# First feed-forward as seven block products per tile, residual stream stored beside it, additions on VectorE

## What was changed

The first feed-forward makes tiles 3 to 21 in seven block products each, like the second; tiles 0 to 2 stay ordinary. The down product of tiles 0 and 1 is copied to its accumulator (`Y`) instead of added to zeros. The blocks T2 and T3 take the memory of the residual stream `H`, so `H` is written to DRAM (`h1_kept`) ahead of it and read back during the last tile. The additions to `H` ahead of the first feed-forward and ahead of the first gated embedding, half of which GpSimd made, are all on VectorE, as are the raw T blocks, their low parts, and the sums of weight blocks. In the second feed-forward the first block product is copied to a room of its own (`f2_part1`), so its copy waits for the bank read of the tile before (`z`) instead of that tile's convolution, and the third block product's copy waits for the convolution. Cut to its core:

```diff
-FAST = (1,)
+FAST_FROM = (3, 2)
+FAST_SKIPS = ((5, 9, 13), ())
...
-        self.part5 = at("wino_part5", [P, HALF], 4096 * 51 + 1984)
+        self.part5 = [at("f1_part5", [P, HALF], 4096 * 51 + 1984), at("f2_part5", [P, HALF], 4096 * 51 + 2048)]
+        self.f2_part1 = at("f2_part1", [P, HALF], 4096 * 51)
...
+        self.h1_kept = dram("h1_kept", (KT, P, T)).ap()
...
-        for i in range(3) if k == 0 else range(k + 2, min(k + 3, KT)):
+        for i in range(2) if k == 0 else range(k + 1, min(k + 2, KT)):
             self.dve_scale_y(tag, i, gain)
-            if i % 2:
-                dve.wait_ge(*self.s("y_scaled").at(tag, i))
-                dve.tensor_tensor(self.H[:, i, :], self.H[:, i, :], self.Y[:, i, :], ALU.add).then_inc(
-                    *self.s("h_added_odd").up(tag, i))
-
-    def pool_add(self, tag):
-        pool = self.nc.gpsimd
-        for k in range(0, KT, 2):
-            pool.wait_ge(*self.s("y_scaled").at(tag, k))
-            pool.tensor_tensor(self.H[:, k, :], self.H[:, k, :], self.Y[:, k, :], ALU.add).then_inc(
-                *self.s("h_added").up(tag, k))
-
-    def act_wait_added(self, tag, k):
-        if k % 2:
-            self.nc.scalar.wait_ge(*self.s("h_added_odd").at(tag, k))
-        else:
-            self.nc.scalar.wait_ge(*self.s("h_added").at(tag, k))
...
+            if t % 2 == 0 and t < FF_TILES - 2:
+                downs[t // 2 - 1] = at
                 at += 2
-                if t % 2 == 0 and t < FF_TILES - 2:
-                    downs[t // 2 - 1] = at
-                    at += 2
-            downs[FF_TILES // 2 - 2], downs[FF_TILES // 2 - 1] = at, at + 2
-            return gates, ups, downs
...
-        for n in FAST:
+        for n, begin in enumerate(FAST_FROM):
             base = (U_FF1, U_FF2)[n]
             gates, ups, downs = self.ff_units(n)
             slots = []
             for t in range(2, FF_TILES):
-                slots += [("P", t, j) for j in range(len(WINO))]
+                if t >= begin:
+                    slots += [("P", t, j) for j in range(len(WINO))]
...
+        self.part1 = [self.f_raw[0][:, 0:HALF], self.f2_part1[:]]
+        at = {"T1": (52, 53, 49, 50), "T2": (9, 10, 11, 12), "T3": (13, 14, 15, 16)}
+        for x, (a, b, c, d) in at.items():
+            self.t_hi[0, x] = pairs(*(tile(f"f1_{x}_hi{i}", k, dt=F32R) for i, k in enumerate((a, b))))
+            self.t_lo[0, x] = pairs(*(tile(f"f1_{x}_lo{i}", k, dt=F32R) for i, k in enumerate((c, d))))
+        for i, x in enumerate(("T1", "T3", "T2", "T4")):
+            self.t_raw[0, x] = pairs(self.Y[:, 2 * i, :], self.Y[:, 2 * i + 1, :])
...
+        if n == 0 and i == 0:
+            for k in range(4):
+                dve.wait_ge(*self.s("f_made").at(n, ("T1", "T3", "T2", "T4")[c // 2], k))
+            dve.tensor_copy(Y[:, c, :], self.pair(p)).then_inc(*self.dve_frees(p, tag, "down", i, c))
+            return
...
+        for t in range(2, FAST_FROM[n]):
+            pg, pu = self.ff_pairs(t)
+            self.pe_product(gates[t], pg, U)
+            self.pe_product(ups[t], pu, U)
...
-        if j == 0:
+        if j == 0 and t > FAST_FROM[n]:
+            act.wait_ge(*(self.s("f_bank_read").at("z", n, t - 1) if n else self.ff_raw_free(n, t)))
+        elif j == 0:
             act.wait_ge(*self.ff_raw_free(n, t))
-        if j == 1 and t > 2:
+        if j == 2 and n:
+            act.wait_ge(*self.ff_raw_free(n, t))
+        if j == 1 and t > FAST_FROM[n]:
             act.wait_ge(*self.s("f_up_rows").at("sum", n, t - 1))
         if j == 4:
             act.wait_ge(*self.s("f_al").at(n, t - 1))
-        dst = {0: raw[:, 0:HALF], 1: self.part5[:], 2: raw[:, HALF:T], 4: up[:, 0:HALF]}[j]
+        dst = {0: self.part1[n], 1: self.part5[n][:], 2: raw[:, HALF:T], 4: up[:, 0:HALF]}[j]
...
-                    dve.tensor_tensor(raw[:, lo], raw[:, lo], self.PS[:, banks[2], :], ALU.add).then_inc(
+                    dve.tensor_tensor(raw[:, lo], self.part1[n], self.PS[:, banks[2], :], ALU.add).then_inc(
...
+        if n == 0 and c >= 0:
+            act.wait_ge(*self.dve_freed(self.ff_fast_pair(i, c), tag, "down", i, c))
+            if c == 0:
+                act.wait_ge(*self.s("f_al").at(n, FF_TILES - 1))
+            if c >= 2:
+                act.wait_ge(*self.s("sq_added").at("f1 out", max(c - 2, 1)))
+            act.activation((self.f_gate[0], self.f_prod[0])[c % 2][:], self.Y[:, c, :], ACT.Square).then_inc(
+                *self.s("sq").up("f1 out", c))
...
+        for k in range(4):
+            self.act_ff_early_operands(0, k)
         self.act_split(U_FF1 + 2)
         for k in range(KT):
             self.act_square("f1", k, [self.f_gate[0][:], self.f_prod[0][:]])
...
             self.dve_part("f1", k, self.uf[0], self.H[:, k, :], gain[:, k:k + 1])
             if k == 0:
                 self.dve_split(U_FF1 + 1)
+        for k in range(4):
+            self.dve_ff_difference(0, k)
...
+            if t == 0:
+                self.act_ff_ah0(n)
+            if n == 0 and t == 0:
+                self.act_split(gates[2])
+                self.act_ff_highs(n, ("T2", "T3"))
+            elif n == 0 and t == 1:
+                self.act_split(ups[2])
...
+            if n == 0:
+                for k in range(4):
+                    self.dve_ff_low(n, ("T1", "T3", "T2")[t], k)
...
-    def pool_ffn1(self):
-        pool = self.nc.gpsimd
-        self.pool_add("f1")
-        for k in range(KT):
-            if k % 2:
-                pool.wait_ge(*self.s("h_added_odd").at("f1", k))
-            elif k == 0:
-                pool.wait_ge(*self.s("h_added").at("f1", KT - 2))
-            pool.memset(self.Y[:, k, :], 0.0).then_inc(*self.s("y_zeroed").up(k))
...
-        for g in range(base + RING, base + 66 + RING):
+        sp, base, at = self.nc.sync, (U_FF1, U_FF2)[n], self.slot_at[n]
+        for k in range(KT if n == 0 else 0):
+            sp.wait_ge(*self.s("h_added").at("f1", k))
+            sp.dma_start(self.h1_kept[k], self.H[:, k, :]).then_inc(*self.d("h_stored").up("f1", k))
+        for g in range(base + (RING + 2, RING)[n], base + 66 + RING):
             self.sp_load(g)
-            if n == 0 and g == base + 67:
+            if n == 0 and g == base + 64:
+                for k in range(KT):
+                    if k % 4 == 0:
+                        sp.wait_ge(*self.s("f_slot").at(n, at["P", FF_TILES - 1, 2 + k // 2]))
+                    sp.dma_start(self.H[:, k, :], self.h1_kept[k]).then_inc(*self.d(f"tile_in{k}").up("h1 back"))
...
-        self.pool_ffn1()
-        self.pool_add("p1")
...
```

More of the change, by code:

```diff
@@ L1432, in ff_units @@
         gates, ups, downs = {0: base, 1: base + 2}, {0: base + 1, 1: base + 3}, {}
[L1433 to L1436, removed]
-                at += 2
-                if t % 2 == 0 and t < FF_TILES - 2:
-                    downs[t // 2 - 1] = at
-                    at += 2
-            downs[FF_TILES // 2 - 2], downs[FF_TILES // 2 - 1] = at, at + 2
-            return gates, ups, downs
[L1443 to L1450, removed]
+        at = base + 4
+        for t in range(2, FF_TILES):
+            gates[t], ups[t] = at, at + 1
+            at += 2
+            if t % 2 == 0 and t < FF_TILES - 2:
+                downs[t // 2 - 1] = at
+                at += 2
+        downs[FF_TILES // 2 - 2], downs[FF_TILES // 2 - 1] = at, at + 2
         return gates, ups, downs
@@ L1470, in ff_plan @@
             for x, (kind, a, b) in enumerate(slots):
+                if kind == "P" and b == 0 and a in FAST_SKIPS[n]:
+                    blocks.append(("skip", a, *blocks[-6][2:]))
                 if kind == "P":
@@ L1485, in ff_plan @@
             for m, block in enumerate(blocks):
+                if block[0] == "skip":
+                    continue
                 step = max(block[2] - AHEAD, blocks[m - 6][3] + 1 if m >= 6 else -1, -1)
                 made.setdefault(step, []).append(m)
[L1488 to L1491, removed]
+            for g in range(base + 66, base + 66 + RING):
+                self.split_after[g] = n, max(block[3] for m, block in enumerate(blocks) if self.ff_room(n, m)[0] == g % RING)
             self.slots[n], self.slot_at[n], self.wblocks[n], self.need[n], self.made[n] = slots, at, blocks, need, made
@@ L1506, in ff_operands @@
         self.t_raw[1, "T4"] = pairs(*(tile(f"f2_T4_raw{i}", k) for i, k in enumerate((43, 45))))
-        for n in FAST:
+        self.part1 = [self.f_raw[0][:, 0:HALF], self.f2_part1[:]]
[5 more added lines that the diff above has]
+            self.t_raw[0, x] = pairs(self.Y[:, 2 * i, :], self.Y[:, 2 * i + 1, :])
+        for n in range(2):
             self.t_hi[n, "T4"], self.t_lo[n, "T4"] = ([part[:, k, HALF:T] for k in range(4)] for part in self.uf[n])
@@ L1552, in act_ff_block @@
             base = (U_FF1, U_FF2)[n]
-            act.wait_ge(*self.s("w_used").at(max(g0 for g0 in range(base, base + 4) if g0 % RING == room)))
```

(197 more changed lines are left out.)

75 lines of the change are left out of this document (15 added, 60 removed).

## The program it belongs to

```python
u = rmsnorm(h, ffn_pre_norm[i])
gate, up = jnp.split(u @ w_gate_up[i], [D_FF], axis=-1)      # D_FF = 2816
y = (jax.nn.silu(gate) * up) @ w_down[i]
h = h + rmsnorm(y, ffn_post_norm[i])
h = h + (p[i] @ ple_proj[i]) * jax.nn.sigmoid(h @ ple_gate[i])
...
def conv_ffn(h, w_gate, w_up, conv_w, conv_b, w_down):        # the second layer's
    g = h @ w_gate
    ...                                                       # causal convolution of g over 3 tokens
    return (jax.nn.silu(conv) * (h @ w_up)) @ w_down
```

## The kernel as it stood

| | |
|---|---|
| median of the runs | 3055.89 us |
| the profiled execution: its own time / its span | 3048.86 / 3047.6 us |
| mean granted TensorE clock | 0.976 of full speed |
| TensorE (PE) busy | 2908.8 us, 95% |
| VectorE (DVE) busy | 1718.1 us, 56% |
| ScalarE (ACT) busy | 1110.7 us, 36% |
| GpSimd (POOL) busy | 104.4 us, 3% |

### Its profile

How to read it: one execution, slowest core, us unless ns; L and a number is a source line. 1 busy time by engine, 2 the same in 40 slices (tenths; PEclk the granted TensorE clock), 3 DMA queues, 4 the chain that set the end, 5 groups by cost and what they waited for, 6 DMA issues and landing times.

```text
span 3047.6 us, 35579 instructions
## 1 busy us (share of the span) xinstructions
PE 2908.8 (95%) x14540; PEld 2429.9 (80%) x14540; DVE 1718.1 (56%) x2306; ACT 1110.7 (36%) x1597; POOL 104.4 (3%) x60
## 2 busy tenths in 40 slices
PE   8999999999999999999999977899999999999999
PEld 6888878887788888888778856788887888888887
DVE  4257667626444444345742267677457677767774
ACT  3144456534211111112431155776433333333342
POOL 0012210022000000000100000000000000000000
PEclk9999999999999999999999989888999999999999
DMA  4111220132111111111121100000211111111122
GB/s 166 49 35 56 77 95 3 36 98 103 53 45 53 45 54 44 54 44 62 42 97 56 42 15 10 22 1 1 90 42 35 55 56 56 42 56 56 49 97 83
DMA packets 45809, 165.61 MB, mean 54 GB/s; under 512 B 5424, under 2 KB 5936, under 8 KB 45648
## 3 DMA queue, kind: packets, MB, share of 16 engines
q1 hardware_dynamic: 45648, 163.34, 16.4%
HBM read 142.09 MB, written 21.23 MB: 54 GB/s over the span
## 4 chain that ended last, share of the span: by engine, by line
PE 83%; DVE 11%; ACT 3%; issue 2%; DMA 0%; SPq 0%; DVEq 0%; ACTq 0%
PE PS L292 18%; PE PS L294 18%; PE PS L296 18%; PE PS L1609 3%; PE PS L1611 3%; PE PS L1610 3%; PE PS L495 2%; PE PS L494 2%; PE PS L496 2%; PE PS L1195 2%; PE PS L717 2%; PE PS L3185 1%; PE PS L1165 1%; PE PS L1180 1%; DVE H L2857 1%
## 5 line engine op out<-in xcount | busy, mean ns | idle before, releaser
L286 DVE TENSOR_TENSOR w_lo<-w_raw,w_hi 128x1024 fp32r<-128x1024 f32 x153 | 193.0, 1268 | 250.0 <-ACT w_hi L280 250.0
L280 ACT ACTIVATE w_hi<-w_raw 128x1024 fp32r<-128x1024 f32 x153 | 160.7, 1053 | 438.7 <-PE PS L296 299.6
L292 PE MATMUL PS<-u_hi_f,w_hi 128*128 128x512 f32 x768 | 239.0, 392 | 7.3 <-DVE u_lo_f L413 4.7
L294 PE MATMUL PS<-u_lo_f,w_hi 128*128 128x512 f32 x768 | 237.7, 391 | 0.0
L296 PE MATMUL PS<-u_hi_f,w_lo 128*128 128x512 f32 x768 | 237.7, 391 | 0.0
L294 PE MATMUL PS<-f_al,w_hi 128*128 128x512 f32 x640 | 197.0, 389 | 0.0
L296 PE MATMUL PS<-f_ah,w_lo 128*128 128x512 f32 x640 | 197.0, 389 | 0.0
L292 PE MATMUL PS<-f_ah,w_hi 128*128 128x512 f32 x640 | 197.0, 389 | 0.0
L292 PEld LDWEIGHTS PS<-u_hi_f,w_hi 128*128 128x128 f32 x768 | 144.3, 189 | 40.2 <-issue 7.4
L294 PEld LDWEIGHTS PS<-u_lo_f,w_hi 128*128 128x128 f32 x768 | 145.0, 189 | 30.3
L296 PEld LDWEIGHTS PS<-u_hi_f,w_lo 128*128 128x128 f32 x768 | 144.9, 189 | 30.3
(11 more groups left out here) (439 smaller groups left out, 6268.4 us busy)
## 6 DMA issues: line engine op xcount, KB each, us to landing
w_raw<-in_weights SPq DMA_DIRECT2D x217, 512.0 KB, 3.6
H<-in_x_t SPq DMA_DIRECT2D x16, 512.0 KB, 4.1
stick_kept<-stick_stage SPq DMA_DIRECT2D x12, 512.0 KB, 2.9
mixer<-stick_kept SPq DMA_DIRECT2D x9, 512.0 KB, 6.7
p_kept<-p_stage SPq DMA_DIRECT2D x8, 512.0 KB, 4.0
h_kept<-H SPq DMA_DIRECT2D x8, 512.0 KB, 5.6
H<-h_kept SPq DMA_DIRECT2D x8, 512.0 KB, 7.5
p_pp<-p_kept SPq DMA_DIRECT2D x8, 512.0 KB, 7.8
```

Source lines behind the costliest of these rows:

```text
L280: act.activation(self.w_hi[i][:], self.w_raw[i][:], ACT.Copy).then_inc(*self.s("w_hi").up(g))
L286: dve.tensor_tensor(self.w_lo[i][:], self.w_raw[i][:], self.w_hi[i][:].bitcast(F32), ALU.subtract).then_inc(*self.s("w_lo").up(g))
L292: ins = e.matmul(banks[i], lh, rh[i], start=first, stop=False)
L294: ins = e.matmul(banks[i], lh, rl[i], start=False, stop=False)
```

## Expected

The prediction took TensorE to bound the kernel where the change acts. Its terms, -51.6 - 8 - 2 - 2 + 4, summed to -60 us, taking 3055.9 to 2996 us, within 2985 to 3010.

## Timing with the edit

The kernel now needs 2.4% less time.

The changed kernel takes 2982.07 us (four runs, 2980.32 to 2984.09), the kernel before, measured again beside it, 3056.23 us. The ratio is 0.9764, with a 95% interval of 0.9749 to 0.9778: 74.2 us faster, the interval being 67.8 to 76.7 us. The forecast was 60 us faster, 2996 us, with a range from 2985 to 3010.

The account below looks back on a forecast made before the run.

Parts of the forecast that it names:

- the main term: First feed-forward: one of eight block products removed for 19 tiles, 228 matmuls at 0.226 us, saves 51.6 us.
- The worry about VectorE: First feed-forward: VectorE delays a PSUM bank or weight block, over 3.5 us per tile, about 3065 us; slower 0.04.
- New waits: Around tiles 0 to 3 of the first feed-forward, while VectorE makes T blocks, splits and copies: 4 us lost.
- The copy's own room: Second feed-forward: the first block product's copy no longer waits for the convolution; 8 us saved of 9.2 us waited.
- The additions: Additions all on VectorE: 2 us saved ahead of the gated embedding, 2 more ahead of the first feed-forward.
- The store and reload of the residual: Beside TensorE's work in the first feed-forward, they cost nothing.

## Review

### Why the prediction was right on the main term and too small in two others

**The main cause.** The kernel is 74.2 us faster, and 46.9 us of that come from matmuls that are no longer made in the body of the first feed-forward, the stage between the token sums (16 small matmuls ahead of each normalization) ahead of its products and those of its output. Seven block products in place of eight, in 19 tiles, are 228 matmuls; at the 0.2265 us at which TensorE streams them this is 51.6 us, and 4.7 us of new waits and their aftermath go off it. In a kernel with the rest of the change (the room of its own and the additions on VectorE) but without the seven products and their T blocks and store, this stage took 697.89 us; with them, 651.01. When the changed kernel made one block product of each of the 19 tiles twice, the stage grew by 50.1 us and the kernel by 51.6 (45 to 58). So TensorE's count sets this stage's time, as the prediction said.

**The worry about VectorE.** The prediction's way to a slower kernel was a wait in every tile, because VectorE has more to do. VectorE's busy time in 150 us of that stage rose from 61 to 100 us, and PE stayed busy for all 150. The second feed-forward, which ran in this form already, had VectorE at 107 us and TensorE busy for 147 of 150.

**New waits, forecast 4 us.** Around tiles 0 to 3 the prediction allowed 4 us for waits while VectorE makes the T blocks. Measured are 4.7 (51.6 less 46.9). One wait, for the low part of tile 2's gate weights, had 2.6 us of idle time. It stands behind VectorE's raw T blocks (12 operations, 762.9 to 770.6 us), the low parts of T1 (`f_T_lo`) and the low part of tile 0's activations (`f_al`), as the chain of the changed kernel shows:

```profile
771.28 1.22 DVE f_gate L2132
772.50 1.13 DVE f_prod L2141
773.85 0.98 issue
774.84 2.19 DVE f_T_lo L1917 x4
777.49 1.22 DVE f_al L1763
778.71 1.15 DVE w_lo L289
779.90 0.73 PE PS L295 x2
780.63 0.81 PE PS L297 x2
781.43 0.85 PE PS L299 x2
```

Behind the wait TensorE fell to half clock, 1.2 GHz, for a while (mean granted clock 0.94 from 760 to 790 us): two matmuls take 0.85 us there and 0.45 at full clock. The kernel that makes one block product twice has the new form with the ordinary form's count of matmuls; in its profiled execution the wait was there, the clock around it was 1.00, and the stage took 3.2 us more than the ordinary one. The stretch at half clock makes up about the other 1.5.

**The copy's own room, forecast 8 us: a step that failed.** In the second feed-forward TensorE waited ten times, 9.2 us in all, for the copy of the first block product, and the change gives this copy a room of its own. The prediction counted 8 us for it, less than the idle time listed, and gave no reason. With this edit alone on the kernel before, the waits were gone and the second feed-forward got 11.9 us shorter, for the same matmuls. The step that failed was to read a wait's cost as its idle time. In the profile, where the ends of matmuls are modelled, a matmul in a stream lasts 0.389 us and the next starts after 0.2265, so each covers 0.16 us of the one ahead. A wait loses this overlap, and a little more at the first matmuls behind it, so each 0.92 us of idle time cost 1.2. The Trainium skill, "TensorE: Matmul & The Clock Gate", section "Single matmul latency", puts a constant of 166 ns at full clock on a single bf16 matmul beside the time of its columns. The passes of fp32 products here are near it: 389 less 226.5, 162.5 ns.

**The additions, forecast 4 us: the larger failed step.** The change takes GpSimd's half of the additions to the residual, in two stages, and gives it to VectorE; 2 us were forecast for each stage. With this edit alone the two stages got 4.7 and 6.7 us shorter, 11.4 together, and the runs 13.2 (7.6 to 16.8). Ahead of the gated embedding the prediction compared two lengths of VectorE's chain, 31.9 against 33.6 us. That comparison was right: from the token sums to the wait that ends last the stage went from 40.95 us to 38.92, 2.0 less. What it put at nothing was TensorE behind that wait. These are the kernel before and then the one after, up to that wait and the next 91 matmuls:

```profile
1456.76:1497.70 40.94, 35.48 (x152) 0.96 0.17 52
1497.70:1520.00 22.30, 22.29 (x91) 0.92 0.16 48
```

```profile
1410.44:1449.30 38.86, 36.69 (x164) 1.00 0.13 41
1449.30:1470.00 20.70, 20.64 (x91) 1.00 0.17 52
```

VectorE in the new order finishes one tile after the other. The wait that ends last is then the one for the seventh of the eight tiles, where it was the sixth's, and 164 matmuls are done where it was 152: 12 matmuls, 2.7 us. And the clock stayed full; before, 91 matmuls took 1.6 us longer. The sum, 2.0, 2.7 and 1.6, is 6.3 of the 6.4 us that this stage gave in the changed kernel.

In the head of the first feed-forward, the stage with the other run of additions, the wait that ends last ended 23.92 us behind the token sums before and 21.31 after, 2.6 us less. Behind it both have 165 matmuls:

```profile
719.78:758.87 39.09, 39.09 (x165) 0.94 0.25 94
722.31:759.43 37.12, 37.12 (x165) 1.00 0.38 156
```

These took 2.0 us less at full clock. The two make the 4.6 us. The stretch at half clock ahead of that wait cost nothing: with both small edits and without the seven products the clock was full all the way, and the stage took 58.32 us, as it did in the kernel with the additions alone, whose clock ahead of the wait was 0.92. The prediction's 2 us for this stage had VectorE's part nearly right and the clock behind the wait at nothing.

**The remainder.** The four stages make 69.9 us, inside the interval of the measured difference (67.8 to 76.7). The other 4 us are not explained, and what would explain them cannot be read from one profiled execution of each kernel: that of the kernel before was 7.4 us faster than its median, that of the changed kernel 2.0 us slower. Stages that no edit touches differ by as much from one execution to the next: the part ahead of the first feed-forward took 695.1 to 701.0 us and the second mixer 684.6 to 688.4 us in the six kernels. Against the forecast of 60 us, 14 were missing: 7 in the additions, 4 in the room and about 4 that no stage shows, less 1 of the new waits. The measured time lies 2.9 us below the range. Shifted by the 4 us of the room or by the 7 of the additions, the range would have held it.

**The store and reload of the residual.** They were forecast to cost nothing, and nothing is seen of them. The store ran in the head of the first feed-forward: from 749 to 757 us the DMA engines were busy 99% of the time, and TensorE made 37 matmuls, as in the 8 us ahead with no DMA at all. That stage took 58.43 us with the store and 58.32 in the kernel that has everything but the seven products and the store. Around the reload, with 31% of the DMA engines busy, 443 matmuls passed in 100 us, as in the stretches at 17%. They were not tried alone.

### What to carry to other kernels

Where TensorE streams without a wait, a matmul taken out is worth the stream's pace, here 228 of them 51.6 us. The sums and splits that it costs on other engines hide as long as TensorE stays busy beside them, and a stage that already runs in the new form shows beforehand whether it does; what did not hide here, 4.7 us, was at the start. A wait of TensorE costs more than the idle time listed, by the overlap that it loses, here 0.92 listed and 1.2 paid, and more if a stretch at half clock comes behind it, here 1.5 us. When a chain of another engine is shortened, count what TensorE still has to do behind its last wait and at what clock, not the chain's length alone.

### What the runs showed of the hardware beyond that

An addition of two 128x1024 fp32 tiles on VectorE took up to 3.31 us beside one on GpSimd, and 1.22 us alone; GpSimd's own took 3.3 us. These are GpSimd's and VectorE's additions ahead of the gated embedding in the kernel before, with the shortest, median and longest in ns:

```profile
L469 POOL TENSOR_TENSOR H<-H,Y x4: 3289/3312/3368, 1465.5 to 1489.7; 128x1024 f32<-128x1024 f32 x4
L462 DVE TENSOR_TENSOR H<-H,Y x4: 1224/1224/3305, 1466.7 to 1495.3; 128x1024 f32<-128x1024 f32 x4
```

It was more than a slower pace. GpSimd's first addition ran from 1465.51 to 1468.88 us; VectorE's, begun at 1466.66, ended at 1469.97, 1.1 us behind GpSimd's end. The three other operations of VectorE that were begun beside one of GpSimd's in this stage, a scaling, a low part of activations and one of weights, each ended 1.1 us behind it as well. That is about as if they had done all their work behind it. All four read two tiles from the on-chip memory.

The Trainium skill, "GPSIMD Engine Reference", in its table of specifications, has the two engines share interfaces to the on-chip memory, with contention for VectorE's operations of two inputs from there. The runs agree: with GpSimd's additions away, all eight on VectorE took 1.22 us:

```profile
L461 DVE TENSOR_TENSOR H<-H,Y x8: 1224/1225/1227, 1460.4 to 1488.2; 128x1024 f32<-128x1024 f32 x8
```

So it did not help to have GpSimd add in parallel: four of VectorE's operations grew by 2.1 us each, which is more than the four additions of 1.22 us that GpSimd took from it.

Whether a stretch at half clock follows a short wait changed between executions. At the start of the second feed-forward's block products PE waits 1.9 us in all six kernels. The mean granted clock of the 37 us around it was 0.95 in four of them: the kernel before, the changed one, the one with the own room alone, and the one with both small edits. It was 1.00 in the other two, whose stage took 1.5 and 1.6 us less than that of kernels with the same edits there.
